# An odd layer's input projection with the gated recurrence and the rotary stage set between its blocks, on one Trainium2 core

**Profiler page.** How to read it: one execution, slowest core, us unless ns; L and a number is a source line. 1 busy time by engine, 2 the same in 40 slices (tenths; PEclk the granted TensorE clock), 3 DMA queues, 4 the chain that set the end, 5 groups by cost and what they waited for, 6 DMA issues and landing times.

```text
span 2551.0 us, 42358 instructions
## 1 busy us (share of the span) xinstructions
PE 2160.0 (85%) x17552; PEld 1930.3 (76%) x17552; DVE 1110.6 (44%) x1446; ACT 570.5 (22%) x819; POOL 202.0 (8%) x318
## 2 busy tenths in 40 slices
PE   7995994999899999999963566666699899999996
PEld 6993992897499999999962214453587699999995
DVE  3536336311344444323336489994321344444222
ACT  3223220210222222212103211111220232222111
POOL 0002211000000000000014501003210000000000
PEclk9986997999999999999987577787799999999998
DMA  3221000262422222222221303103353222222220
GB/s 140 70 68 38 4 4 20 75 239 91 173 67 75 82 82 82 79 89 87 74 66 60 90 0 102 52 27 85 109 209 141 87 67 83 82 82 89 76 83 38
DMA packets 73255, 208.33 MB, mean 82 GB/s; under 512 B 11352, under 2 KB 34040, under 8 KB 67360
## 3 DMA queue, kind: packets, MB, share of 16 engines
q1 hardware_dynamic: 56208, 143.50, 17.9%
q0 software_dynamic: 13584, 60.80, 6.5%
q10 hardware_dynamic: 3328, 2.10, 0.3%
HBM read 197.68 MB, written 8.67 MB: 81 GB/s over the span
## 4 chain that ended last, share of the span: by engine, by line
PE 74%; DVE 14%; issue 6%; ACT 2%; POOL 2%; POOLq 1%; DMA 1%; DVEq 0%; SPq 0%; ACTq 0%
PE ps L393 40%; PE ps L1694 11%; PE ps L884 5%; PE ps L336 5%; DVE SC L2070 3%; DVE SC L2067 3%; PE ps L545 2%; PE ps L1473 1%; PE ps L1455 1%; PE ps L1399 1%; PE ps L1397 1%; POOLq L2132 1%; DVE SC L1976 1%; DVE SC L1972 1%; PE ps L1945 1%
## 5 line engine op out<-in xcount | busy, mean ns | idle before, releaser
L393 PE MATMUL ps<-split 128*128 128x288 f32 x7632 | 1039.9, 299 | 69.1 <-DVE split L466 39.7
L393 PEld LDWEIGHTS ps<-split 128*128 128x128 f32 x7632 | 1034.8, 191 | 72.3 <-issue 59.6
L416 DVE TENSOR_TENSOR split<-ring,split 128x1024 fp32r<-128x1024 f32 (+1 forms) x191 | 246.5, 1292 | 651.7 <-ACT split L410 651.7
L410 ACT ACTIVATE split<-ring 128x1024 fp32r<-128x1024 f32 (+1 forms) x191 | 212.0, 1113 | 791.2 <-PE ps L393 522.5
L1694 PE MATMUL ps<-hidden_high,split 128*128 128x288 f32 x1408 | 248.2, 299 | 10.9 <-DVE split L416 10.9
L1694 PEld LDWEIGHTS ps<-hidden_high,split 128*128 128x128 f32 x1408 | 210.6, 191 | 11.3 <-issue 11.3
L1694 PE MATMUL ps<-hidden_low,split 128*128 128x288 f32 x704 | 152.4, 298 | 0.0
L336 PE MATMUL ps<-H,ring 128*128 128x288 f32 x512 | 124.9, 406 | 1.0 <-ACT H L347 1.0
L336 PEld LDWEIGHTS ps<-H,ring 128*128 128x128 f32 x512 | 97.1, 190 | 27.9 <-issue 1.2
L1694 PEld LDWEIGHTS ps<-hidden_low,split 128*128 128x128 f32 x704 | 115.1, 191 | 0.0
L2013 PE MATMUL ps<-PJ,SC 64*128 64x128 f32 (+3 forms) x64 | 20.5, 731 | 67.9 <-DVE SC L2080 41.5
(11 more groups left out here) (427 smaller groups left out, 2380.1 us busy)
## 6 DMA issues: line engine op xcount, KB each, us to landing
ring<-in_w_gu SPq DMA_DIRECT2D x88, 512.0 KB, 3.5
ring<-in_w_d SPq DMA_DIRECT2D x32, 704.0 KB, 4.1
PJ<-in_mk POOLq DMA_DIRECT2D x12, 1024.0 KB, 9.0
ring<-in_w_ein SPq DMA_DIRECT2D x22, 512.0 KB, 3.6
ring<-in_w_oin SPq DMA_DIRECT2D x17, 512.0 KB, 3.5
ring<-in_w_xk SPq DMA_DIRECT2D x16, 512.0 KB, 3.9
SC<-in_mv POOLq DMA_DIRECT2D x8, 1024.0 KB, 12.9
ring<-in_w_xv SPq DMA_DIRECT2D x16, 512.0 KB, 3.8
```

The lines of the kernel that those rows point to most:

```text
L393: mm = nc.tensor.matmul(ps[:, 2 * (o % 2) + h, 0:HT], lhsT[:, c % 2, w], rhs[:, kt, h * HT:(h + 1) * HT], start=(kt == 0 and n == 0), stop ...
L410: nc.scalar.activation(g.w_parts[0][:, c % 2, :], ring[:, b % SLOTS, 0:g.kt * P], ACT.Copy).then_inc(S("w_high"), 1)
L416: nc.vector.tensor_tensor(wl[:, c % 2, :], ring[:, (g.g0 + c) % SLOTS, 0:g.kt * P], wh[:, c % 2, :], ALU.subtract)\
```

**Old kernel.**

- median of 3 runs: 2555.42 us (2552.2 to 2555.59)
- the profiled execution: 2552.68 us, span 2551.0 us
- PE busy: 2160.0 us, 85% of the span
- DVE, ACT, POOL busy: 1110.6, 570.5, 202.0 us
- chain that ended last: PE 74%, DVE 14%, issue 6%, POOL and its queue 3%
- odd projection to its last take: about 1199 to 1318 us of the span
- C and rotary, to the first index score: 1318 to 1437 us

**Reference program.**

```python
h = rms_norm(x, norm_mix[1])
pc, pd = split_cols(h @ o_w_in, [2 * C_W, P_D])          # the odd projection, 17 blocks of 128 rows
# C: gate branch gp, input xi; a short causal convolution, two block-diagonal sigmoid gates, a linear recurrence
xc = conv4(xi); gx = sigmoid(xc @ wx + bx); ga = sigmoid(xc @ wa + ba)
log_a = 8 * ga * log_sigmoid(lam); a = exp(log_a)
h_t = a_t * h_(t-1) + sqrt(1 - a_t**2) * gx_t * xc_t
yc = h * gelu(gp)
# D: rotary on q, k, qi, ki; index scores pick the top keys for the prompt and, over pages of a cache, for the sequences
yd = attend(rope(q), rope(k), v, rope(qi), rope(ki), wi)
x = x + concat(yc, yd) @ o_w_out
```

**Modification.** The projection's blocks are computed in another order (`OIN_TILES`: the convolution's input first, then the index and key rows, the q rows, v, and the gate branch last). The functions `c_*` go, and the head of `d_rope_*` too; their pieces are called after a given block c of the projection on each engine, one after another in PSUM banks 4 to 7. C's small outputs and states move from `SC` to `carry`, its gate weights to a free part of `PM`, the decay into the place of its input. The reciprocal goes: 1 - a*a is now -(a*a + 1) * tanh(log a), with ACT's square of a, one product on DVE and the sign in the root's scale. C's weights and the rotary tables are loaded at the projection's start. POOL turns q before the index pages instead of after, and both POOL and SP read the page numbers of two of their four sequences before the projection has ended.

```diff
+OIN_TILES = [4, 5, 6, 7, 16, 14, 15, 12, 8, 9, 10, 11, 13, 0, 1, 2, 3]
-            if g is G_EIN:
+            if g in (G_EIN, G_OIN):
...
+        def oin_dve(dve, link):
...
+            def after(it, c):
+                dve.wait_ge(S("out_taken"), G_OIN.o0 + c + 1)
+                if c == 0:
+                    dve.wait_ge(S("late_in"), 64)
+                if c < 4:
+                    taps_dve(dve, c, link)
...
+                if c in (4, 5, 6):
+                    lam_dve(dve, c - 4, link)
+                if c == 9:
+                    dve.wait_ge(S("d_rot"), 1)
+                    turn_dve(dve, K1, K1, 4, 0, 1, 0, link)
+                    turn_dve(dve, QI[:, 0, :], QI[:, 0, :], 6, 2, 3, 1, link)
+                    dve.wait_ge(S("l_sig"), 8)
+                    nc.vector.tensor_tensor(GX, GX, XC, ALU.mult).then_inc(S("l_logs"), 1)
...
+                if c == 12:
+                    dve.wait_ge(S("l_decay"), 9)
+                    nc.vector.scalar_tensor_tensor(GA, A2, 1.0, GA, ALU.add, ALU.mult).then_inc(S("l_logs"), 1)
+                if c == 13:
...
+                    link(nc.vector.tensor_tensor(GX, GX, GA, ALU.mult))
...
+                if c == 14:
+                    for k in range(4):
+                        link(nc.vector.tensor_tensor_scan(XC[:, k, :], CA[:, k, :], GX[:, k, :], 0.0, ALU.mult, ALU.add))
...
+            dve.wait_ge(S("l_decay"), 11)
+            nc.vector.tensor_tensor(H[:, 0:4, :], XC, GP, ALU.mult).then_inc(S("l_out"), 1)
...
+        def oin_act(act):
...
+                if c in (12, 13):
+                    n = c - 12
+                    act.wait_ge(S("d_rot"), 4 + n)
+                    nc.scalar.activation(flat(RT[:, 2 * n:2 * n + 2, :]), ps[:, 4:8, 0:HT], ACT.Copy).then_inc(S("q_roped"), 1)
...
+        def oin_pe(pe):
...
+                if 5 <= c < 9:
+                    gates((c - 5) // 2, (c - 5) % 2)
+                if c == 9:
+                    pe.wait_ge(S("cst_in"), 32)
+                    pe.wait_ge(S("l_sig"), 8)
+                    turned((4, C("rot64"), K1), (6, C("rot32"), QI[:, 0, :]))
...
         def d_rope_pool(pool):
 
-            pool.wait_ge(S("late_in"), 64)
-            pool.wait_ge(S("q_roped"), 1)
+            pool.wait_ge(S("q_roped"), 2)
             nc.gpsimd.tensor_tensor(Q1, Q1, bc(ROT[:, 0, :], 4), ALU.mult).then_inc(S("q_roped"), 1)
             nc.gpsimd.tensor_tensor(RT, RT, bc(ROT[:, 1, :], 4), ALU.mult).then_inc(S("q_roped"), 1)
...
         def pages_in(sp):
             sp.wait_ge(S("b_in"), 160)
+            known = {b: numbers(sp, b) for b in (0, 2)}
             taken(G_OIN)(sp)
             for b in (0, 2, 4, 6):
-                index_pages(sp, b)
+                index_pages(sp, b, known.get(b))
...
-                taken(G_OIN)(pool)
+                for dst, name in ((LCV, "lcv"), (LH0, "lh0"), (WXA, "wxa"), (ROT, "rot")):
+                    pool.dma_start(dst, a[name]).then_inc(S("late_in"), 16)
                 pool.wait_ge(S("cst_in"), 32)
...
                 pool.wait_ge(S("l_conv_out"), 1 + NS)
                 pool.dma_start(out["conv"], CO).then_inc(S("stored"), 16)
+                d_rope_pool(pool)
+                known = {b: numbers(pool, b) for b in (1, 3)}
+                taken(G_OIN)(pool)
+                for b in (1, 3, 5, 7):
+                    index_pages(pool, b, known.get(b))
                 pool.dma_start(out["v"], V1).then_inc(S("stored"), 16)
-                for b in (1, 3, 5, 7):
-                    index_pages(pool, b)
-                d_rope_pool(pool)
                 pool.wait_ge(S("l_h_out"), 2)
...
```

More of the change, by code:

```diff
@@ L1734, in build @@
[L1734 to L1753, removed]
-            o, _ = PCOL["lam"]
-            lam = par[:, o:o + 4]
[L1757 to L1808, removed]
-            act.wait_ge(S("d_rot"), 1)
-            nc.scalar.activation(flat(RT), all_banks, ACT.Copy).then_inc(S("q_roped"), 1)
-            act.wait_ge(S("l_logs"), 3)
-            nc.scalar.activation(GA, GA, ACT.Sqrt).then_inc(S("l_decay"), 1)
-            nc.scalar.activation(GP, GP, ACT.Gelu_apprx_tanh).then_inc(S("l_decay"), 1)
@@ L1815, in c_pe @@
-        def c_pe(pe):
-            pe.wait_ge(S("l_tap"), 36)
-            for x in range(2):
-                if x:
-                    pe.wait_ge(S("l_sig"), 4)
-                for k in range(4):
-                    for h in range(2):
-                        mm = nc.tensor.matmul(ps[:, 2 * k + h, 0:HT], WXA[:, x, k, :], XC[:, k, h * HT:(h + 1) * HT],
-                                              start=True, stop=True)
-                mm.then_inc(S("l_gates"), 1)
+        CA = XI
+        A2 = PJ[:, 17:21, :]
@@ L1827, in build @@
+        WXA = PMt[:, 12 * T:12 * T + 1024].rearrange("p (x k n) -> p x k n", x=2, k=4)
+        LH0 = carry[:, 0:32].rearrange("p (k b) -> p k b", k=4)
+        LCV = carry[:, 32:128].rearrange("p (k b j) -> p k b j", k=4, b=NS)
+        CO = carry[:, 128:236].rearrange("p (k n) -> p k n", k=4)
+        HO = carry[:, 236:272].rearrange("p (k n) -> p k n", k=4)
+        LS8, LU, LR, LP = (carry[:, 272 + 4 * i:276 + 4 * i] for i in range(4))
+        TMPS = H[:, 2:4, :]
         ROT = H[:, 4:8, :]
@@ new lines, in oin_pe, with turned, gates, after @@
+        def oin_pe(pe):
+            def turned(*parts):
+                for o, lhsT, src in parts:
+                    for h in range(2):
+                        mm = nc.tensor.matmul(ps[:, o + h, 0:HT], lhsT, src[:, h * HT:(h + 1) * HT], start=True, stop=True)
+                mm.then_inc(S("d_rot"), 1)
+            def gates(x, n):
+                if n == 0 and x == 0:
+                    pe.wait_ge(S("late_in"), 64)
+                pe.wait_ge(S("l_tap"), 18 * (n + 1))
+                if x + n:
+                    pe.wait_ge(S("l_sig"), 4 * x + 2 * n)
+                for k in range(2):
+                    for h in range(2):
+                        mm = nc.tensor.matmul(ps[:, 4 + 2 * k + h, 0:HT], WXA[:, x, 2 * n + k, :], XC[:, 2 * n + k, h * HT:(h + 1) * HT],
+                                              start=True, stop=True)
+                mm.then_inc(S("l_gates"), 1)
+            def after(c):
+                if 5 <= c < 9:
+                    gates((c - 5) // 2, (c - 5) % 2)
+                if c == 9:
+                    pe.wait_ge(S("cst_in"), 32)
+                    pe.wait_ge(S("l_sig"), 8)
+                    turned((4, C("rot64"), K1), (6, C("rot32"), QI[:, 0, :]))
+                if c == 10:
+                    pe.wait_ge(S("d_roped"), 2)
+                    turned((4, C("rot32"), QI[:, 1, :]), (6, C("rep32")[0:32, :], KW[0:32, :]))
+                if c == 11:
+                    pe.wait_ge(S("d_roped"), 4)
+                    turned((4, C("rotrep")[0:32, :], KW[0:32, :]))
+                if c == 12:
+                    pe.wait_ge(S("d_roped"), 5)
+                    turned((4, C("rot64"), Q1[:, 0, :]), (6, C("rot64"), Q1[:, 1, :]))
+                if c == 13:
+                    pe.wait_ge(S("q_roped"), 1)
+                    turned((4, C("rot64"), Q1[:, 2, :]), (6, C("rot64"), Q1[:, 3, :]))
+            split_product(pe, G_OIN, norm=3, after=after)
@@ L2138, in index_pages @@
                 eng.dma_start(KI4[b // 4][j, g * PAGE:(g + 1) * PAGE],
-                              a["pool_ki"][ds(page(eng, b, g), 1)].rearrange("o d n -> (o d) n")).then_inc(S(f"ki{b // 4}_{b % 2}"), 16)
+                              a["pool_ki"][ds(pages[g] if pages else page(eng, b, g), 1)].rearrange("o d n -> (o d) n")).then_inc(S(f"ki{b // 4}_{b % 2}"), 16)
         def key_pages(eng, n, i, pages):
```

165 lines of the change are left out of this document (111 added, 54 removed).

**Forecast.** POOL's page issue was taken as the limit behind layer 1's projection. Last take 1318.15 + 17.6 + 9 = 1344.8, then 63.3 and 41.95: page scores at 1450.1, 79.6 earlier; 2552.68 - 79.6 = 2473.1, said as 2474 us, range 2461 to 2491.

**Effect.** The kernel now needs 3.2% less time.

| | kernel before | the change |
|---|---|---|
| median of four runs each | 2553.81 us | 2471.99 us |
| lowest to highest | 2547.38 to 2555.59 | 2466.87 to 2474.08, and one of 2616.96 |
| ratio to before, 95% interval | | 0.9683 [0.966, 0.9705] |
| profiled execution (its span) | 2552.68 us | 2469.9 us (2468.2) |

The forecast was 2474 us, in 2461 to 2491. One of the change's four runs, 2616.96 us, was disturbed (granted clock 0.80 instead of 0.93); it is not in the ratio, and without it the median is 2469.9.

What follows compares the result with a forecast made beforehand.

Steps and rivals of the forecast that it cites:

- PE pieces, +17.6: Gate and rotary matmuls set between the projection's blocks: 34 at 0.52 us add 17.6 us to PE's path.
- Slots at nothing: DVE's pieces beside the projection's blocks cost nothing: in slots 0 to 3 they need 5.9 of 6.4 us.
- Rival C: The projection's slots are too full for DVE here and there: 2481 to 2488 us, chance 0.15.
- +9 for DVE beside POOL: Before block 16, DVE products and POOL's q multiplications take turns: 8.4 us PE wait, 1.7 slower block, taken as 9.
- Rival A: DVE and POOL don't stand in each other's way, or POOL's q starts early enough: 2468 us, chance 0.18.
- POOL's branch: From the projection's last take through POOL's 64 index pages and stores to the landed memory: 63.3 us; page scores ready at 1450.1.
- Rival B: Reading page numbers ahead on POOL saves little, 18 us more on its branch: 2491 us, chance 0.10.
- Square to last product, 41.95 us: From ACT's square of the memory to the last index product, 41.95 us as before, with nothing in it changing.
- Which branch is later, by 4.3 us: Before the page scores, POOL's branch ends at 1450.1, 4.3 us behind DVE's branch.
- DVE's branch: Behind the last take: gelu, product and copies, first score at 1353.1, then 92.7 us; ready for the page scores at 1445.8.
- Rival D: Late DVE makes PE stand between projection blocks, the clock falls, blocks take 12.8 us: 2594 us, chance 0.02.
- Rival E: Pieces are in the projection's slots, but one wait holds DVE until the end; 40 us gained: 2512 us, chance 0.03.

Runs made afterwards that it cites:

- short q: The changed kernel with POOL's three q multiplications cut to 8 of 576 columns, every wait kept: 2463.11 us.
- q late: The changed kernel with POOL's q multiplications behind all index pages and the memory's load between the two halves of the pages: 2461.2 us, again 2459.2 us.

**Why the prediction was right, point by point.**

- **Where it is bounded.** Right: POOL's page issue was ahead of everything, and the change moved q in front of it. That this order alone is not the gain was shown: with q amid the pages and all else as before, DVE's C bounds the stretch and 14.2 of the 77.3 us come. The rest needs C and rotary out of that stretch too. Two parts of the change had no run of their own: the removed reciprocal, which is 14.55 us of the C that bounds there, and SP's reads ahead.
- **PE pieces, +17.6.** From the first piece (1242.64) to the block behind the last one (1311.59) lie nine pieces, eight blocks of 6.40 us and one wait of 0.60: 68.95 - 51.2 - 0.6 = 17.2 us. Right. (The trace counts each of these matmuls twice: the eight of the prediction are the x16 in the earlier trace rows.)
- **Slots at nothing.** Right: one row of 240 matmuls in 32.36 us without a wait. DVE ran its four tap slots 5.9 us apart, and 3.1 us more in each was too much by 5.6 us of waits. Rival C is refuted, and the one wait of its kind is 0.60 us, in slot 13 for ACT's copy.
- **+9 for DVE beside POOL.** Right in place and kind, 10.15 in size: 7.69 of waiting (8.4 said) and 2.46 for the block at a lower clock, granted 0.72 while it ran (1.7 said). The two parts that the prediction works out come to 10.1; it took 9 without a reason, and that is where this term is short. DVE's chain took 1331.63 - 1312.75 = 18.9 us (19.3 said), but block 16 also waited for the take of block 14, 0.74 us right behind the low part, which the prediction had left out. The run with short q gives 10.2 for all of it, and keeps the 0.6 us of wait for ACT's copy, which is no part of it. The Trainium skill, "SBUF — State Buffer", section "Who interferes with whom", says that a DVE instruction with two SBUF inputs contends with a GpSimd instruction that reads SBUF, and that the order of issue decides which of the two blocks; the trace agrees on both sides (DVE's 0.22 us became 5.07 behind POOL, POOL's 5.04 became 7.11 behind DVE). Rival A is refuted.
- **POOL's branch, 63.3 us from the last take to the landed memory.** It took 1407.37 - 1342.17 = 65.2, up to ACT's square. 18.36 for the known pages (18.5 said) and the spacing of the others were right. The reads were not: 7.8 us was said, at 0.24 us each. The first transfer left 13.6 us behind q in four executions whose last take lay 11.1 to 11.8 us behind q (13.58, 13.61 and 13.61 in the change, 13.59 with slots 0 to 3 overfilled), so there the 32 reads, not the take, set it. So the 0.24 was mis-sized, and one row could not tell: the 16 reads ahead of the key pages leave POOL idle for 3.91 us in the earlier trace rows, but for 8.94, 9.60 and 9.42 in the three executions of the change, 0.24 to 0.60 a read if they fill it. Behind the short q the first transfer left after 18.37 us, 0.57 a read; that the reads set it there too is not shown, and what makes them cheap or dear is open. On the branch it is a small matter: the first transfer left 1.95 us behind the last take in the change, 1.5 in the run without reads ahead, and 0.70 with q late, where the reads were long done. Rival B is refuted: known numbers are worth 14.8 to 17.5 us.
- **Square to last product, 41.95 us.** From the square to the page scores it was 40.8.
- **Which branch is later, by 4.3 us.** Right: 3.75 (5.92 and 3.69 in the other executions), and with the memory loaded early that wait is gone. DVE's branch had its first score 9.3 us behind the last take (8.3 said) and was ready 93.0 later (92.7 said).
- **Rival D** would have needed the low clock to stay in two thirds of the blocks. It did not even with DVE overfilled by design: one block of four ran in 8.13 us, none in 12.8. How it would be with all slots overfilled was not tried. One reading there was wrong: the trace of the kernel before has a lower clock not "only after long waits". From 160.00 to 188.20, in layer 0's projection, PE is busy without a gap, in part with matmuls of one output row, and its granted clock is 0.65 up to 173.20 and 0.85 behind it; the block of the earlier trace rows follows small matmuls with no wait. **Rival E** is refuted by the slots' rows.

The sum was 79.6 and is 77.3: inside the stage the last take ends 28.2 us later than before instead of 26.6, POOL's branch is 1.9 longer than said, and 1.1 came back between the square and the page scores. In the two other executions of the change the stage gained 75.2 and 74.6. That the times came so near 2474 is in part luck: of the 82.8 us between the two profiled executions 5.5 lie outside the stage, where nothing was changed.

**What to carry to other kernels.**

Work that waits behind a long list of transfer issues is gained by running it in the slots of a dense matmul stage, as long as the other engine's piece and its share of the block take less than a block, or the lead of the blocks before covers the rest; count it slot by slot, as here. What should not be moved there is a GpSimd product beside DVE products of two SBUF tensors: put it beside instructions that read one, such as a search, and 10 us come back. Where a removed wait was the last to end, look for what it had hidden on the same engine before you count on the whole of it.
